# A hybrid diffusion step on one core: waits moved in the expert selection, and gate and activation multiplied into the weights in one operation

## The chip, the cores and the metric

One core of one Trainium2 chip runs the whole step. The metric is device time in microseconds (us), the median of several executions. A difference of about 0.2% (3.9 us here) can be told from none.

## The reference, cut to what matters

One layer on 640 tokens (128 of a prompt, 512 of a latent grid): a state-space and short-convolution mixer, then a product-key retrieval of single-neuron experts (PEER), which takes most of the time. For each token and each of 8 heads, 16 of 16,384 experts are chosen; an expert is a row u of 1024 numbers and a row v of 1024.

```python
s = jnp.einsum("thse,sne->thsn", q, sk)              # q: (128 tokens, 8 heads, 2, 128)
s1, i1 = lax.top_k(s[:, :, 0], 16)
s2, i2 = lax.top_k(s[:, :, 1], 16)
cand = (s1[..., :, None] + s2[..., None, :])         # 16 x 16 sums
top, pos = lax.top_k(cand, 16)
idx = jnp.take_along_axis(cidx, pos, axis=-1)        # cidx = 128 * i1 + i2
gate = jax.nn.softmax(top, axis=-1)
hid = jnp.einsum("thkd,td->thk", expert_u[idx], xb)
act = jax.nn.gelu(hid) * gate
y = jnp.einsum("thk,thkd->td", act, expert_v[idx])
```

## The kernel before

Everything is float32. The tokens are worked in 5 blocks of 128 (block 0 the prompt), each with 8 heads: 40 heads `G` in a row. The table in memory holds u and v side by side, 8 KB an expert.

The 128 tokens of a block stand in 4 groups of 32 (`TG`, `NTG`). A gather fetches, for one head and one k of 16, the rows of 128 expert uses: 128 partitions x 8 KB, 1 MB. Partition 32s + i of gather k belongs to token 32 (k % 4) + i and its choice 4s + k // 4, so that 16 gathers carry the 128 x 16 experts of a head. There are 640 gathers.

The engines' queues are written out by hand and run in order; semaphores tie them.

- POOL issues the gathers (line 1914). Each waits until its row buffer (slot) is free: `v_done` counts the pairs of products that have read it. The slots are 8 for the first 100 gathers and 11 after (`slot_ring`). Ahead of each gather stands a no-op that carries the wait. A head's first gather also waits for `topk_done`, its expert indices.
- VectorE (DVE) runs, for each gather, `dot` (line 1728): the u half times the token's row `h2r`, summed into one number. A dot is two instructions.
- ScalarE (ACT) runs `gelu` on a pair of dots (line 1278).
- VectorE then runs `weigh` for the pair, two dots later: gelu times gate (line 1737, 128x2), then that times `fold` (128x32, ones where partition and token agree) to two matrices of weights 128x32 (line 1740, `wgt`, two pairs of buffers). The first waits for `gelu_done`, the second for `act_done` (the first) and `v_done` (the pair of two before).
- TensorE (PE) runs `add_rows` (line 867): 8 products of the weights with the v halves, which add up in PSUM over the 8 heads of a block.

Between the dots of head G, VectorE does the selection of head G + 1 in stages, one ahead of each dot: `best_keys` (lines 1668 to 1670), `next_keys` (1674, 1675), `best_sums` (1680 to 1683), `next_sums` (1687, 1688), `match_places` (1693 to 1695), `experts_and_gates` (1700 to 1706) and, two dots later, `take_experts` (1712, 1713): TensorE has by then spread indices and gates over the token groups (`spread_experts`, line 853), and VectorE copies the gates to `gate` and the indices to `gidx`, which releases POOL.

Inside a stage a helper, `Chain`, gives each instruction an increment of one semaphore and then waits on VectorE for all of them; with `hold=True` a no-op follows the wait and carries it. So a stage ends with a wait, and the dot behind it stands behind that wait.

During heads 0 to 5 TensorE also computes the mixer of the latent tokens (`latent_front`, lines 938 to 985, a part between every two dots), and VectorE its element work. During heads 6 to 14 it computes the queries of the latent tokens, two blocks of 16 products a head (line 835), which ScalarE copies out (1263), and their scores (844, copied by 1267 to 1270). After head 15 only the experts are left, and at each block's end a residual and a norm.

Of the kernel before, what the change touches and what calls it, by code (L numbers as in the profile page):

```python
# [8 lines left out]
ALU = mybir.AluOpType  # L9
# [34 lines left out]
LATE_AT = 6 * TOPK + 4  # L44
TG = 32
# [33 lines left out]
class Chain:  # L79
# [5 lines left out]
    def __call__(self, *instructions, hold=False):  # L85
        for ins in instructions:
            self.n += 1
            ins.then_inc(self.sem, 1)
        self.eng.wait_ge(self.sem, self.n + self.base)
        if hold:  # L90
            self.eng.nop(nofuse=True)


def build(nc, xT, condT, cols, w_mod, w_u, w_tiles, w_o, ssm, bc, dskip, skT, w_query, table, y_out, st_out, kfull):
    ctx = ExitStack()
    with ctx:
# [250 lines left out]
        act_done = sem("act_done")  # L347
# [156 lines left out]
        def _(pe):  # L504
# [352 lines left out]
            def add_rows(G, g):  # L857
# [563 lines left out]
        def _(dve):  # L1421
# [237 lines left out]
            NT = 25  # L1659

            def best_keys(cl, t):

                if t < NQC:
# [6 lines left out]
                   *[V.match_replace(sc2[:, h, :], m16[:, h, 0:8], src[:, h, :], NEG) for h in range(2)], hold=True)  # L1670

            def next_keys(cl, t):

                cl(*[V.max(m16[:, h, 8:16], sc2[:, h, :]) for h in range(2)], hold=True)
                cl(*[V.max_index(i16[:, h, 8:16], m16[:, h, 8:16], sc2[:, h, :]) for h in range(2)])

            def best_sums(cl, t):

                c2 = cand.rearrange("p (a b) -> p a b", a=TOPK)
                cl(tt(c2, m16[:, 0, :].rearrange("p (a b) -> p a b", b=1).broadcast_to([P, TOPK, TOPK]),  # L1680
                      m16[:, 1, :].rearrange("p (a b) -> p a b", a=1).broadcast_to([P, TOPK, TOPK]), ALU.add), hold=True)
                cl(V.max(top[:, 0:8], cand), hold=True)
                cl(V.max_index(pos[:, 0:8], top[:, 0:8], cand), V.match_replace(cand2, top[:, 0:8], cand, NEG), hold=True)

            def next_sums(cl, t):

                cl(V.max(top[:, 8:16], cand2), ts(small[:, 0:1], top[:, 0:1], -1.0, None, ALU.mult), hold=True)
                V.max_index(pos[:, 8:16], top[:, 8:16], cand2).then_inc(cand_ready, 1)
                dve.wait_ge(cand_ready, t + 1)

            def match_places(cl, t):
# [287 lines left out]
```

## Time and profile before

| | |
|---|---|
| median of 3 runs | 1942.64 us (1942.29 to 1944.19) |
| the profiled execution | 1939.85 us, its span 1938.1 us |
| busy over the span | TensorE 62%, VectorE 73%, ScalarE 19%, POOL 37% |
| moved by DMA | 753.25 MB, 671.13 of them by the gathers; 392 GB/s of memory traffic over the span |
| the chain that ended last | DMA 31%, TensorE 30%, VectorE 26%, issue 11%, ScalarE 2% |

The profile is that of one execution. Its busy time counts work, not waits; the share of an engine is an average over stages with different limits. A chain of waits is followed back from the last instruction: at each step to what released it. L1728 is line 1728 of the kernel; names in a row are the program's (`r` is a large buffer that holds the gathered rows, among others). "128x1024" is partitions x elements. Idle time in brackets is that of the engine ahead of the instruction, with what ended it.

### The profile page before, as it was taken

The page shows a single profiled execution, that of the slowest core. Times are in us where ns is not written, and L with a number is a line of the kernel's source. Part 1 is how long each engine was busy: PE and PEld are TensorE (multiplying, and loading weights), DVE is VectorE, ACT ScalarE, POOL GpSimd, SP SyncE. Part 2 cuts the span into 40 slices and gives each one's busy share as a digit, 9 for nine tenths or more (in the row PEclk, how much of TensorE's full clock was granted, in tenths as well). Part 3 has the DMA queues.
Part 4 walks back from the last instruction along what each step waited for, and adds up shares of the span by engine and source line. Part 5 has one row for each costly group of instructions (what it writes and reads, how often), then busy time and mean ns, then how long its engine had stood idle before and what let it go on. Part 6 is the DMA issues. An engine that isn't in the chain of part 4 may idle for free.

```text
span 1938.1 us, 22600 instructions
## 1 busy us (share of the span) xinstructions
PE 1196.4 (62%) x7716; PEld 473.1 (24%) x7716; DVE 1418.3 (73%) x3894; ACT 373.2 (19%) x845; POOL 720.4 (37%) x666
## 2 busy tenths in 40 slices
PE   6999898999767777774643434453444454444434
PEld 3569643444322322220210000111000010111001
DVE  8968567777766776668777777777777778877775
ACT  5142341221122111111210011121111011111010
POOL 0000233343533433335444444444444444344441
PEclk9999899999878877775655555565555565555555
DMA  9855699999999999999999999999999999999994
GB/s 373 328 200 199 277 391 400 374 414 417 385 421 378 409 421 417 396 397 401 421 421 423 421 421 421 421 421 420 420 418 413 420 410 400 421 419 417 414 416 192
DMA packets 120979, 753.25 MB, mean 389 GB/s; under 512 B 12240, under 2 KB 27856, under 8 KB 33568
## 3 DMA queue, kind: packets, MB, share of 16 engines
q0 software_dynamic: 92160, 671.13, 84.2%
q1 hardware_dynamic: 28704, 80.69, 11.0%
q8 instruction: 60, 0.98, 0.2%
q14 instruction: 55, 0.45, 0.1%
HBM read 749.12 MB, written 11.04 MB: 392 GB/s over the span
## 4 chain that ended last, share of the span: by engine, by line
DMA 31%; PE 30%; DVE 26%; issue 11%; ACT 2%; POOL 0%; SPq 0%; DVEq 0%; POOLq 0%; ACTq 0%
DMA r<-table,gidx 20%; DMA mix_r<-table,gidx 8%; DVE r L1728 8%; PE bank L867 7%; PE bank L835 6%; PE bank L972 3%; PE bank L985 2%; DMA r<-w_u 2%; DVE mix_r L1728 2%; DVE wgt L1740 1%; PE bank L802 1%; PE bank L565 1%; DVE r L1695 1%; DVE i L1669 1%; DVE r L1670 1%
## 5 line engine op out<-in xcount | busy, mean ns | idle before, releaser
L1914 POOL DMA_INDIRECT r<-table,gidx x542 | 604.6, 1115 | 887.8 <-PE bank L867 712.6
L867 PE MATMUL bank<-r,wgt 128*32 128x512 f32 x2168 | 494.0, 914 | 577.4 <-DVE wgt L1740 577.2
L1728 DVE CUSTOM_DVE_ANT_0 r<-r 128x1024 f32<-128x1024 f32 x542 | 659.2, 1224 | 212.8 <-DMA r<-table,gidx 198.8
L867 PEld LDWEIGHTS bank<-r,wgt 128*32 128x32 f32 x2168 | 56.4, 130 | 884.1 <-DVE wgt L1740 844.8
L1278 ACT ACTIVATE r<-r 128x2 f32<-128x2 f32 x320 | 65.1, 204 | 1016.0 <-DVE r L1728 1015.5
L867 PE MATMUL bank<-mix_r,wgt 128*32 128x512 f32 x392 | 131.2, 971 | 123.6 <-DVE wgt L1740 123.6
L1914 POOL DMA_INDIRECT mix_r<-table,gidx x98 | 107.8, 1100 | 138.3 <-PE bank L867 114.7
L1728 DVE CUSTOM_DVE_ANT_0 mix_r<-mix_r,r 128x1024 f32<-128x1024 f32 x98 | 119.6, 1224 | 41.5 <-DMA mix_r<-table,gidx 39.0
L1737 DVE TENSOR_TENSOR r<-r 128x2 f32<-128x2 f32 x320 | 50.3, 157 | 118.9 <-ACT r L1278 118.9
L835 PE MATMUL bank<-hT_r,r 128*128 128x512 f32 x256 | 120.8, 627 | 0.9 <-ACT hT_r L1132 0.9
L1740 DVE TENSOR_TENSOR wgt<-fold,r 128x64 f32<-128x64 f32 x320 | 72.0, 225 | 11.1
L835 PEld LDWEIGHTS bank<-hT_r,r 128*128 128x128 f32 x256 | 50.2, 201 | 75.8 <-issue 75.8
L1278 ACT ACT_TABLE_LOAD x51 | 65.4, 1283 | 0.9
L985 PE MATMUL bank<-mix_r,r 128*128 128x512 f32 x128 | 61.0, 619 | 0.0
L867 PEld LDWEIGHTS bank<-mix_r,wgt 128*32 128x32 f32 x392 | 14.2, 135 | 186.3 <-DVE wgt L1740 178.3
L972 PE MATMUL bank<-hT_r,r 128*128 128x512 f32 x128 | 59.1, 604 | 0.0
L853 PEld LDWEIGHTS bank<-r,ident 128*32 128x32 f32 x1280 | 43.1, 139 | 46.7 <-DVE r L1706 39.9
L1728 DVE DVE_READ_ACCUMULATOR2_ANT r<- 128x1 f32 x640 | 53.0, 83 | 0.0
L1274 ACT ACT_TABLE_LOAD x40 | 51.3, 1283 | 0.7
L892 PE MATMUL bank<-mix_r,modrow 128*128 128x512 f32 x80 | 46.9, 723 | 3.2 <-ACT r L1293 1.9
L853 PE MATMUL bank<-r,ident 128*32 128x8 f32 x1280 | 46.8, 195 | 1.5 <-DVE r L1706 1.5
L1668 DVE MAX8 r<-r 128x8 f32<-128x128 f32 x80 | 19.4, 284 | 23.4 <-ACT r L1270 15.9
(360 smaller groups left out, 1508.1 us busy)
## 6 DMA issues: line engine op xcount, KB each, us to landing
r<-w_mod SPq DMA_DIRECT2D x24, 1024.0 KB, 9.8
r<-wq_heads SPq DMA_DIRECT2D x14, 1024.0 KB, 8.0
r<-table,gidx POOLq DMA_INDIRECT x542, 17.5
wq_heads<-w_query SPq DMA_DIRECT2D x8, 1024.0 KB, 11.6
r<-w_tiles SPq DMA_DIRECT2D x12, 512.0 KB, 8.2
x_r<-w_tiles SPq DMA_DIRECT2D x10, 512.0 KB, 5.9
hT_r<-xT SPq DMA_DIRECT2D x4, 640.0 KB, 6.1
r<-w_u SPq DMA_DIRECT2D x1, 2048.0 KB, 30.4
```

Source lines behind the costliest of these rows:

```text
L835: last = mm(bank[2 + h][:, :], wqb[:, k, h * P:(h + 1) * P], hT[:, k, CTX:T], start=(k == 0), stop=(k == KD - 1))
L853: last = mm(bank[3][TG * s:TG * s + TG, 8 * tg:8 * tg + 8], ident[:, TG * tg:TG * tg + TG], gi[:, :, 4 * s:4 * s + 4], start=True, stop=True)
L867: last = mm(bank[ACC[b % 2][h]][to:to + TG, :], wgt[:, g % 2, e, :], rows[SLOT[G * TOPK + k]][:, D + h * 512:D + (h + 1) * 512], start=(G ...
L892: last = mm(bank[at[h]][:, :], modrow[:, tg // 2, tg % 2 * P:(tg % 2 + 1) * P], h2tok[:, 512 * h:512 * h + 512], start=True, stop=True)
L972: last = mm(bank[(4, 5, 7)[r]][:, :], wtl[(tile + 2) % 3][:, k, :], hT[:, k, CTX:T], start=(k == 0), stop=(k == KD - 1))
L985: last = mm(bank[OUT_BANK[m % 3]][:, :], woA[:, m % 4, k, :], mixl[:, k, :], start=(k == 0), stop=(k == KD - 1))
L1274: A(e16, top, ACT.Exp, bias=small[:, 0:1], accum_out=small[:, 1:2]).then_inc(exp_done, 1)
L1278: A(gel[:, par, 2 * g:2 * g + 2], hid[:, par, 2 * g:2 * g + 2], ACT.Gelu_apprx_tanh).then_inc(gelu_done, 1)
L1728: V.tensor_tensor_reduce(row, row, h2r[tg], 1.0, 0.0, ALU.mult, ALU.add, hid[:, par, k:k + 1]).then_inc(dot_done, 1)
L1737: wl(tt(a, a, gate[:, par, 2 * g:2 * g + 2], ALU.mult))
L1740: tt(wgt[:, g % 2, :, :], fold[:, :].rearrange("p (a m) -> p a m", a=1).broadcast_to([P, 2, TG]), a.rearrange("p (g m) -> p g m", m=1).bro ...
L1914: G_.indirect_dma_start(rows[SLOT[j]], None, table, bass.IndirectOffsetOnAxis(gidx[:, e, k:k + 1], 0)).then_inc(row_in[SLOT[j]], 16)
```

## The change

`Chain` learns to put its increments without waiting (`wait=False`), and to wait later (`wait()`). The stages of the selection now wait at the start of the next stage for what the last one computed, behind the dot, and two no-ops in front of a dot and one between two steps go. Line 1694's two conversions of the key indices become one product with a column pair (128, 1), `key_step`. The sum over places signals TensorE by itself (`gi_ready` counts two a head).

In `weigh` the two steps become: below head 16 (`SPREAD_AT`), two instructions, each `fold` times gelu times gate with a column of 128 as scalar; from head 16 on, one product of 128x64 of gelu and `spread_gates`. The latter are `fold` times gate for all 16 k of a head, a product of 128x512 that stands in `take_experts` in place of the copy to `gate`, ahead of the copy of the indices. The weights get 6 pairs of buffers, and `weigh` no longer waits for `v_done`. POOL's no-op ahead of each gather goes; the gather carries its wait itself.

```diff
     def __call__(self, *instructions, hold=False, wait=True):
...
-        self.eng.wait_ge(self.sem, self.n + self.base)
+        if wait:
+            self.wait()
         if hold:
             self.eng.nop(nofuse=True)
+    def wait(self):
+        self.eng.wait_ge(self.sem, self.n + self.base)
...
             def best_keys(cl, t):
...
-                   *[V.match_replace(sc2[:, h, :], m16[:, h, 0:8], src[:, h, :], NEG) for h in range(2)], hold=True)
+                   *[V.match_replace(sc2[:, h, :], m16[:, h, 0:8], src[:, h, :], NEG) for h in range(2)], wait=False)
             def next_keys(cl, t):
+                cl.wait()
                 cl(*[V.max(m16[:, h, 8:16], sc2[:, h, :]) for h in range(2)], hold=True)
-                cl(*[V.max_index(i16[:, h, 8:16], m16[:, h, 8:16], sc2[:, h, :]) for h in range(2)])
+                cl(*[V.max_index(i16[:, h, 8:16], m16[:, h, 8:16], sc2[:, h, :]) for h in range(2)], wait=False)
...
             def match_places(cl, t):
+                dve.wait_ge(cand_ready, t + 1)
...
-                   ts(i12[:, 0, :], i16[:, 0, :], float(NKEY), None, ALU.mult), V.tensor_copy(i12[:, 1, :], i16[:, 1, :]))
+                   tt(i12, i16[:, :, :], key_step, ALU.mult))
...
             def experts_and_gates(cl, t, par):
+                cl.wait()
                 cl(tt(e4, e4, i12.rearrange("p (k h) j -> p k h j", k=1).broadcast_to([P, TOPK, 2, TOPK]), ALU.mult))
-                if t:
-                    dve.wait_ge(gi_mm, t)
-                cl(V.tensor_reduce(gi[:, 1, :], eq.rearrange("p (k x) -> p k x", k=TOPK), AX.X, ALU.add))
+                V.tensor_reduce(gi[:, 1, :], eq.rearrange("p (k x) -> p k x", k=TOPK), AX.X, ALU.add).then_inc(gi_ready, 1)
...
             def take_experts(cl, t, par):
...
-                cl(V.tensor_copy(gate[:, par, :].rearrange("p (k g) -> p k g", g=NTG), out[:, 0]))
+                if t < SPREAD_AT:
+                    cl(V.tensor_copy(gate[:, par, :].rearrange("p (k g) -> p k g", g=NTG), out[:, 0]))
+                else:
+                    cl(tt(spread_gates[:, par].rearrange("p (s g) m -> p s g m", g=NTG),
+                          fold[:, :].rearrange("p (s g m) -> p s g m", s=1, g=1).broadcast_to([P, NTG, NTG, TG]),
+                          bank[3][:, 0:2 * TOPK].rearrange("p (g a s m) -> p a s g m", g=NTG, a=2, m=1)[:, 0].broadcast_to([P, NTG, NTG, TG]), ALU.mult))
                 V.tensor_copy(gidx[:, par, :].rearrange("p (k g) -> p k g", g=NTG), out[:, 1]).then_inc(topk_done, 1)
...
             def weigh(G, par, g):
                 n = NPR * G + g
-                wl = Chain(dve, act_done, n)
                 dve.wait_ge(gelu_done, n + 1)
-                a = gel[:, par, 2 * g:2 * g + 2]
-                wl(tt(a, a, gate[:, par, 2 * g:2 * g + 2], ALU.mult))
-                if n >= 2:
-                    dve.wait_ge(v_done, 2 * (n - 1))
-                tt(wgt[:, g % 2, :, :], fold[:, :].rearrange("p (a m) -> p a m", a=1).broadcast_to([P, 2, TG]),
-                   a.rearrange("p (g m) -> p g m", m=1).broadcast_to([P, 2, TG]), ALU.mult).then_inc(wgt_ready, 1)
+                if G < SPREAD_AT:
+                    for e in range(2):
+                        k = 2 * g + e
+                        last = stt(pair_weights(n)[:, e, :], fold[:, :], gel[:, par, k:k + 1], gate[:, par, k:k + 1].broadcast_to([P, TG]), ALU.mult, ALU.mult)
+                else:
+                    last = tt(pair_weights(n), spread_gates[:, par, 2 * g:2 * g + 2, :],
+                              gel[:, par, 2 * g:2 * g + 2].rearrange("p (e m) -> p e m", m=1).broadcast_to([P, 2, TG]), ALU.mult)
+                last.then_inc(wgt_ready, 1)
...
-                    pool.nop(nofuse=True)
                     G_.indirect_dma_start(rows[SLOT[j]], None, table,
```

VectorE's order, at the first stage of the selection of head 23 (`ISA` is a dot and its second instruction; `i` the key indices, `row_in3` a slot's landing), before:

```order
L1669 MAX_INDEX i<-r 128x8
L1670 MATCH_REPLACE r<-r 128x128 x2
L1728 ISA r<-r 128x1024 [waits topk_seq,row_in3]
L1728 ISA r 128x1
L1737 TENSOR_TENSOR r<-r 128x2 [waits gelu_done]
L1740 TENSOR_TENSOR wgt<-fold,r 128x64 [waits v_done,act_done]
L1674 MAX r<-r 128x8 x2
```

and now:

```order
L1680 MAX_INDEX i<-r 128x8
L1681 MATCH_REPLACE r<-r 128x128 x2
L1747 ISA r<-r 128x1024 [waits row_in3]
L1747 ISA r 128x1
L1759 TENSOR_TENSOR wgt<-x_r,r 128x64 [waits gelu_done]
L1686 MAX r<-r 128x8 [waits topk_seq]
L1686 MAX r<-r 128x8
```

The wait for the stage's own results has moved from the dot to the next stage's first MAX, and one weighing instruction stands where two stood.

VectorE's order where the same head takes its indices (the rows around `take_experts`; `bank` is PSUM), before:

```order
L1728 ISA r<-r 128x1024 [waits row_in7]
L1728 ISA r 128x1
L1712 COPY r<-bank 128x16 [waits gi_mm]
L1713 CAST gidx<-bank 128x16 [waits topk_seq]
L1728 ISA r<-r 128x1024 [waits row_in0]
```

and now:

```order
L1747 ISA r<-r 128x1024 [waits row_in7]
L1747 ISA r 128x1
L1728 TENSOR_TENSOR x_r<-fold,bank 128x512 [waits gi_mm]
L1731 CAST gidx<-bank 128x16 [waits topk_seq]
L1747 ISA r<-r 128x1024 [waits row_in0]
```

The indices, which release POOL, still come second; what stands ahead of them is 128x512 in place of 128x16.

## Rows read from the trace of the kernel before

**Rows 1.** busy time by stage (windows; PE PEld DVE ACT POOL, TensorE clock, DMA share, GB/s)

```profile
215.00:510.00 295.00, 271.68 (x1385) 130.74 (x1386) 202.14 (x548) 75.09 (x141) 108.86 (x98) 0.98 0.99 398
510.00:904.00 394.00, 274.47 (x1320) 100.20 (x1323) 276.77 (x782) 76.95 (x178) 160.66 (x147) 0.74 0.99 403
904.00:1921.00 1017.00, 452.39 (x2566) 101.27 (x2560) 759.84 (x2113) 144.46 (x348) 442.68 (x395) 0.54 1.00 414
```

**Rows 2.** chain that ended last, 560 to 850 us, shares by line

```profile
by line: PE bank L835 30.4%; issue 14.9%; DVE r L1728 11.2%; PE bank L867 7.6%; PE bank L844 4.6%; DVE mix_r L1728 2.4%; DVE wgt L1740 2.1%; PE bank L892 2.0%; DVE r L1695 1.7%; DVE r L1703 1.7%; DVE r L1700 1.7%; DVE i L1669 1.3%; ACT r L1
```

**Rows 3.** the same chain in order of time: start us, us, what

```profile
676.90 7.06 PE bank L835 x16
...
853.09 8.42 PE bank L835 x16
...
862.51 7.06 PE bank L835 x16
```

**Rows 4.** DMA queues, 676.9 to 853.1 us: packets, MB, share of 16 engines

```profile
q1 hardware_dynamic: 1616, 4.72, 7.1%
```

**Rows 5.** timeline of DVE, dots of late heads: start us, us, what [idle before]

```profile
1380.08 1.23 DVE L1728 CUSTOM_DVE_ANT_0 r<-r 128x1024 f32<-128x1024 f32 x1 [1.23 <-DMA r<-table,gidx]
...
1382.56 1.23 DVE L1728 CUSTOM_DVE_ANT_0 r<-r 128x1024 f32<-128x1024 f32 x1 [0.92 <-DMA r<-table,gidx]
...
1386.02 1.23 DVE L1728 CUSTOM_DVE_ANT_0 r<-r 128x1024 f32<-128x1024 f32 x1 [2.23 <-DMA r<-table,gidx]
```

**Rows 6.** DMA queues, 1382.5 to 1386 us

```profile
q14 instruction: 1, 0.01, 0.6%
```

**Rows 7.** DMA queues, 930 to 1922 us

```profile
q14 instruction: 29, 0.24, 0.1%
```

**Rows 8.** the page: busy time with instruction counts, and an instruction queue

```profile
PE 1196.4 (62%) x7716; PEld 473.1 (24%) x7716; DVE 1418.3 (73%) x3894; ACT 373.2 (19%) x845; POOL 720.4 (37%) x666
...
q8 instruction: 60, 0.98, 0.2%
```

**Rows 9.** timeline of DVE, a late selection among dots

```profile
1517.13 0.27 DVE L1670 MATCH_REPLACE8 r<-r 128x128 f32<-128x128 f32 x1
1517.55 1.23 DVE L1728 CUSTOM_DVE_ANT_0 r<-r 128x1024 f32<-128x1024 f32 x1
...
1518.70 0.15 DVE L1737 TENSOR_TENSOR r<-r 128x2 f32<-128x2 f32 x1
1518.89 0.22 DVE L1740 TENSOR_TENSOR wgt<-fold,r 128x64 f32<-128x64 f32 x1
1519.03 0.48 DVE L1674 MAX8 r<-r 128x8 f32<-128x128 f32 x2
...
1519.96 0.29 DVE L1675 FIND_INDEX8 i<-r 128x8 uint32<-128x128 f32 x1
1520.28 1.23 DVE L1728 CUSTOM_DVE_ANT_0 r<-r 128x1024 f32<-128x1024 f32 x1
...
1527.25 0.25 DVE L1693 TENSOR_SCALAR ab<-pos 128x16 uint32<-128x16 uint32 x2
```

**Rows 10.** DVE groups by shape: xcount | busy us, mean ns | idle before

```profile
L1695 DVE TENSOR_TENSOR r<-ab,iota 128x512 f32<-128x512 uint32 x40 | 27.7, 693 | 1.4
...
L1706 DVE TENSOR_SCALAR r<-r,small 128x16 f32<-128x16 f32 x40 | 9.4, 234 | 1.4
...
L1694 DVE TENSOR_SCALAR r<-i 128x16 f32<-128x16 uint32 x40 | 6.8, 169 | 0.0
...
L1740 DVE TENSOR_TENSOR wgt<-fold,r 128x64 f32<-128x64 f32 x320 | 72.0, 225 | 11.1
...
L1434 DVE SCALAR_TENSOR_TENSOR sv<-sv 128x32 f32<-128x32 f32 x1 | 0.2, 191 | 0.0
```

**Rows 11.** source view of the gathers, line 1914

```profile
DMA to landing us min/median/max: 6.0/17.5/21.2
```

**Rows 12.** waits: who waited for whom, us in total, times, longest

```profile
POOL r L1914 <- DVE gidx L1713: 70.9, 10, 49.4
```

More of the change, by code:

```diff
@@ L44 @@
 LATE_AT = 6 * TOPK + 4
+SPREAD_AT = 2 * HEADS
 TG = 32
@@ L83, in __init__, with __call__ @@
         self.eng, self.sem, self.n, self.base = eng, sem, 0, base
-    def __call__(self, *instructions, hold=False):
+    def __call__(self, *instructions, hold=False, wait=True):
         for ins in instructions:
@@ L233, in build, with pair_weights @@
         gidx = sb("gidx", [P, 2, TOPK], U32)
+        spread_gates = part(x_r, 0, 2 * TOPK * TG).rearrange("p (a k m) -> p a k m", a=2, k=TOPK)
+        late_weights = cond[:, :, :].rearrange("p (s e) m -> p s e m", e=2)
+        def pair_weights(n):
+            return wgt[:, n % 6] if n % 6 < 2 else late_weights[:, n % 6 - 2]
         def col(a, n=1):
@@ L866, in add_rows @@
                         to = TG * ((k + 2 * h) % NTG)
-                        last = mm(bank[ACC[b % 2][h]][to:to + TG, :], wgt[:, g % 2, e, :], rows[SLOT[G * TOPK + k]][:, D + h * 512:D + (h + 1) * 512],
+                        last = mm(bank[ACC[b % 2][h]][to:to + TG, :], pair_weights(NPR * G + g)[:, e, :], rows[SLOT[G * TOPK + k]][:, D + h * 512:D + (h + 1) * 512],
                                   start=(G % HEADS == 0 and k < NTG), stop=(G % HEADS == HEADS - 1 and k >= TOPK - NTG))
@@ L1677, in best_sums @@
             def best_sums(cl, t):
                 c2 = cand.rearrange("p (a b) -> p a b", a=TOPK)
+                cl.wait()
                 cl(tt(c2, m16[:, 0, :].rearrange("p (a b) -> p a b", b=1).broadcast_to([P, TOPK, TOPK]),
-                      m16[:, 1, :].rearrange("p (a b) -> p a b", a=1).broadcast_to([P, TOPK, TOPK]), ALU.add), hold=True)
+                      m16[:, 1, :].rearrange("p (a b) -> p a b", a=1).broadcast_to([P, TOPK, TOPK]), ALU.add))
                 cl(V.max(top[:, 0:8], cand), hold=True)
-                cl(V.max_index(pos[:, 0:8], top[:, 0:8], cand), V.match_replace(cand2, top[:, 0:8], cand, NEG), hold=True)
+                cl(V.max_index(pos[:, 0:8], top[:, 0:8], cand), V.match_replace(cand2, top[:, 0:8], cand, NEG), wait=False)
@@ L1685, in next_sums, with match_places @@
             def next_sums(cl, t):
+                cl.wait()
                 cl(V.max(top[:, 8:16], cand2), ts(small[:, 0:1], top[:, 0:1], -1.0, None, ALU.mult), hold=True)
                 V.max_index(pos[:, 8:16], top[:, 8:16], cand2).then_inc(cand_ready, 1)
+            def match_places(cl, t):
                 dve.wait_ge(cand_ready, t + 1)
-            def match_places(cl, t):
                 cl(ts(ab[:, :, 0], pos[:, :], 4, None, ALU.logical_shift_right), ts(ab[:, :, 1], pos[:, :], 15, None, ALU.bitwise_and),
-                   ts(i12[:, 0, :], i16[:, 0, :], float(NKEY), None, ALU.mult), V.tensor_copy(i12[:, 1, :], i16[:, 1, :]))
+                   tt(i12, i16[:, :, :], key_step, ALU.mult))
@@ L1695, in match_places @@
                 cl(tt(e4, ab[:, :, :].rearrange("p k (h j) -> p k h j", j=1).broadcast_to([P, TOPK, 2, TOPK]),
-                      iota[:, :].rearrange("p (k h j) -> p k h j", k=1, h=1).broadcast_to([P, TOPK, 2, TOPK]), ALU.is_equal))
+                      iota[:, :].rearrange("p (k h j) -> p k h j", k=1, h=1).broadcast_to([P, TOPK, 2, TOPK]), ALU.is_equal), wait=False)
             def experts_and_gates(cl, t, par):
+                cl.wait()
                 cl(tt(e4, e4, i12.rearrange("p (k h) j -> p k h j", k=1).broadcast_to([P, TOPK, 2, TOPK]), ALU.mult))
-                if t:
-                    dve.wait_ge(gi_mm, t)
@@ L1818, in _ @@
             cl = Chain(dve, topk_seq)
+            dve.wait_ge(dm_ready, 1)
+            cl(V.memset(dcol[:, 0:1], float(NKEY)), V.memset(dcol[:, 1:2], 1.0), wait=False)
             for n in range(5):
```

10 lines of the change are left out of this document (5 added, 5 removed).

## The prediction

> **What bounds the kernel now.** I read the windows by stage first. The 640 gathers of 1 MB (rows of the expert table) start at about 215 us, and from there three stages differ [rows 1]. From 215 to 510 us (heads 0 to 5, eight slots) TensorE is busy 271.7 of 295 us: its queue of projections is the bound, and 23.3 us are left idle. From 510 to 904 us (heads 6 to 14) it is busy 274 of 394 us and VectorE 277: neither is full. From 904 us on (heads 15 to 39) VectorE is busy 760 of 1017 us and the DMA engines are full (share 1.00, 414 GB/s).
>
> The middle stage is a loop of computation. The chain that ended last holds no DMA there: it is TensorE's query products (line 835), VectorE's dots (L1728), selection and weighing, and the time put down to "issue" [rows 2]. Two blocks of 16 products stand one after the other in every head, the first starting at 676.90 and, four heads later, at 853.09 us [rows 3]: 176.2/4 = 44.05 us a head. After the second block VectorE works through the selection without a pause, and the next head's blocks wait for it. DMA is close behind: 64 gathers at 2.48 us (below) are 158.7 us, the weights' and outputs' queue takes 7.1% of 176.2 = 12.5 us [rows 4], so 5.0 us are left over in four heads, 1.25 a head.
>
> In the late stage a dot starts whenever a gather lands: 1380.08, then 1382.56, a pace of 2.48 us [rows 5]. The third dot there comes at 1386.02, 3.46 us after the second and after 2.23 us of idle: 0.98 us late. In that stretch one packet of an instruction queue moved [rows 6]; in all 29 of them did from 930 to 1922 us [rows 7], 0.24 MB/29 = 8 KB each. The other instruction queue carried 0.98 MB in all, and TensorE has 2 x 7716 instructions [rows 8]: 64 bytes each, so that queue is TensorE's and 8 KB are 128 instructions of the other engines. VectorE shows 2113 instructions in the late stage [rows 1], 85 in each of 25 heads; with the 20 stand-alone waits and no-ops that the code issues in a head (the views leave them out) it is 105, and 24 heads x 105/128 = 19.7 blocks. POOL (two instructions a gather) makes 6 and ScalarE (348/128) 3 of the 29. So code loading delays the gathers that it runs beside.
>
> **The change, part by part.**
>
> *Moved waits in the selection.* A plain pair overlaps: the MAX8 at 1519.03 starts 0.08 us before the weighing ahead of it ends (1518.89 + 0.22). After a wait it does not: the FIND_INDEX8 ends at 1520.25 and the dot starts at 1520.28. After a wait and a no-op the gap is 0.15 us (1517.40 to 1517.55) [rows 9]. The change takes two such no-ops and waits away in front of a dot (2 x 0.23), three plain waits in front of a dot and one behind the reduction (4 x 0.11), one no-op between two steps (about 0.1), and one of four small conversions (a start every 0.08 us by the pair of 0.25 us that lasts 171 ns each) [rows 9]. Sum: 0.46 + 0.44 + 0.1 + 0.08 = 1.1 us a head. What waited behind these waits on VectorE was a dot whose row is long there in the first two stages. The waits come back at the head of the next stage, behind a dot of 1.23 us, and have been met by then: nothing.
>
> Here a rule speaks against the change. The Trainium skill (VectorE: DVE Perf Modes, section The DRAIN you can't avoid) says that the pipeline flush between two operations cannot be skipped by leaving semaphores out, "the semaphore costs nothing extra here". By it this term would be 0 and the sum 9.6 us smaller; the 0.08 us overlap against the 0.03 us gap speak for the row.
>
> *Weighing below head 16.* Before, 0.15 and 0.22 us, 0.41 us from first start to end [rows 9]. Now two SCALAR_TENSOR_TENSOR of 128x32 with a column as scalar. Without one it took 191 ns; a column adds 234 - 169 = 65 ns by TENSOR_SCALAR [rows 10], so about 256 ns each. Between 0.27 us (191 ns and 0.08 us behind each other) and 0.51 us (no overlap) I take no change; ends per head -1.1 and +0.8 us. The wait for v_done ahead of the second product goes; the idle time before that product is 11.1 us over 320 of them, 35 ns each [rows 10], a plain wait's gap, so v_done held nothing and the four added buffers are worth nothing.
>
> *Weighing from head 16.* One product of 0.22 us in place of 0.41 saves 8 x 0.19 = 1.5 us of VectorE a head; the laid-out gates cost 0.69 us (a 128x512 operation, L1695) in place of a copy of 128x16, some 0.17 us as L1694 [rows 10], 0.52 us a head, and stand ahead of the expert indices. VectorE waits for DMA here, so both are worth 0; the cover is the queue of gathers (17.5 us from issue to landing at the median, 6.0 when it is empty) [rows 11]. POOL waited only ten times for indices, 70.9 us with the first, of 49.4, among them [rows 12].
>
> *POOL's no-op* ahead of each gather: 0, POOL is busy 443 of 1017 us [rows 1]; bounds 0 to 0.1 us a head where a slot is late.
>
> *First selection, tail.* The first runs alone on VectorE: three no-ops of 0.1 us go, and half of it shows behind TensorE. The last weighing is 0.2 us shorter. Together 0.4 us (0 to 0.6).
>
> *Fewer instructions.* From head 16, 8 products, 8 second waits, 3 no-ops, 5 other stand-alone waits and 1 conversion go: 25 of 105. 24 x 80/128 = 15.0 blocks in place of 19.7. At 0.98 us [rows 5] that is 4.6 us. Lower end 0 (the step had another cause); upper end 7.6 us if POOL's blocks, which halve from 6 to 3, cost as much. I take VectorE's alone, since its blocks are the frequent ones.
>
> This is the second place where a rule says otherwise: the Trainium skill (Runtime: NRT & Kernel Launch, section Instruction fetch mechanics) has blocks of 16 KB and calls the cost of a boundary "mostly hidden". By it this term would be 0. The trace has 8 KB blocks outside TensorE and a step of 0.98 us.
>
> **Sum.** Middle stage, heads 6 to 14: 1.1 us a head of the chain, but DMA allows only 1.25 less its own steps (88/128 x 0.98 = 0.67 us a head), 0.58. Between 0.58 and 1.1, I take 0.8: 9 x 0.8 = 7.2 us (ends 2.5 and 10.8). First stage: TensorE covers most; half of that per head, 6 x 0.4 = 2.4 us (ends 0 and 4.5). Late stage 4.6 (0 to 7.6), edges 0.4. Sum 14.6 us. The profiled execution took 1939.85 us, which gives 1925.2; the median of the runs is 2.8 us above it, so 1942.6 - 14.6 = **1928.0 us**.
>
> **The rivals.**
> 1. Moved waits buy nothing, as in a flush that is paid anyway, or the middle stage is already DMA's. Only code loading and edges stay: 1942.6 - 5.0 = 1937.6 us. For it: 5.0 us of spare DMA time in four heads are few. Against: no DMA in the chain [rows 2]. Chance 0.13. The rule of the DRAIN section of the Trainium skill would give this.
> 2. Code loading is no cause of the late steps, the selection is as forecast: 1942.6 - 10.0 = 1932.6 us. Against: [rows 5, 6]. Chance 0.17. The rule on instruction fetch of the Trainium skill would give this.
> 3. Both: no change, 1942 us, chance 0.08. That compiled code keeps the waits in some other form is here too, with 0.02 more.
> 4. Slower: the laid-out gates stand ahead of the indices, every head from 16 on gets its first gather 0.52 us later, and the gathers run dry at each boundary: 24 x 0.52 = 12.5 us; with the waits worth nothing, 1942.6 + 12.5 - 4.6 = 1950.5 us. It decides only if the landing time falls from 17.5 towards 6.0 us at the boundaries [rows 11]; the selection's 1.1 us also outweigh 0.52. Chance 0.05.
>
> **How the numbers follow.** The forecast has 0.55, the rivals 0.13, 0.17, 0.10 and 0.05. The range: all terms at their best ends are 4.5 + 10.8 + 7.6 + 0.6 = 23.5 us, 1919; at the other side it reaches to the first rival, 1938, and so holds the first two and leaves out the others (0.15) and a little beyond the low end. A measurement here can tell some 0.2% (3.9 us) from no change. Faster by more: 0.55 + 0.17 + most of 0.13 = 0.84; the same: 0.11; slower: 0.05.
>
> **What would show it.** Right: blocks of the middle stage less than 43.5 us apart; a dot starting before the operation ahead of it ends, where a wait stood; some 21 packets in the late instruction queue where 29 stood (VectorE 15, POOL 3, ScalarE 3); a late pace of 2.48 us as before, with fewer steps of 0.98. Wrong: blocks still 44 us apart (waits are free, or DMA bounds), as many or as long steps, POOL waiting for indices in most late heads with landing times well below 17 us, or two weighing operations that take more than 0.5 us.

## The result, and the profile after

The changed kernel takes 1922.02 us (median of 6 runs, 1920.48 to 1926.08) where the kernel before, on the same chips, takes 1943.41 (6 runs, 1938.34 to 1945.52). The ratio is 0.9899, 95% interval 0.9884 to 0.9914: 1.0% faster, 21.4 us between the medians. The forecast of 1928.0 us was 6 us too high, and the time lies inside the range.

The two profiled executions differ by less, 1938.1 and 1920.1 us of span, since that of before ran below its median and that of the change at its median. These 18.0 us can be divided by the dots. The timeline of VectorE, before: dot 96 (the last of head 5), dot 240 (the last of head 14) and dot 640 (the last of all).

```profile
511.41 1.22 DVE L1728 CUSTOM_DVE_ANT_0 r<-r 128x1024 f32<-128x1024 f32 x1
...
904.16 1.28 DVE L1728 CUSTOM_DVE_ANT_0 r<-r 128x1024 f32<-128x1024 f32 x1 [0.85 <-DMA r<-table,gidx]
...
1920.97 1.23 DVE L1728 CUSTOM_DVE_ANT_0 r<-r 128x1024 f32<-128x1024 f32 x1 [0.89 <-DMA r<-table,gidx]
```

The same three dots in the changed kernel, where the dot stands in line 1747:

```profile
508.08 1.22 DVE L1747 CUSTOM_DVE_ANT_0 r<-r 128x1024 f32<-128x1024 f32 x1
...
892.76 1.23 DVE L1747 CUSTOM_DVE_ANT_0 r<-r 128x1024 f32<-128x1024 f32 x1 [0.93 <-DMA r<-table,gidx]
...
1903.17 1.23 DVE L1747 CUSTOM_DVE_ANT_0 r<-r 128x1024 f32<-128x1024 f32 x1 [1.09 <-DMA r<-table,gidx]
```

Dot 96 is 3.3 us earlier, dot 240 11.4, dot 640 17.8. So the first stage gave 3.3 us (forecast 2.4, and 0.4 for the edges), the middle stage 8.1 (7.2), the late stage 6.4 (4.6), and what follows the last dot 0.2.

The windows by stage answer to [rows 1]; the columns are the same. The second and third are set to the stages as they now lie. The first begins 5 us ahead of the first gather (215.58 us) and so holds other work than that of [rows 1]; windows that can be compared stand in the section on why the prediction was right.

```profile
210.00:505.00 295.00, 274.62 (x1517) 134.26 (x1509) 202.10 (x551) 79.07 (x148) 109.34 (x98) 0.98 0.98 397
505.00:893.00 388.00, 274.91 (x1337) 101.31 (x1337) 275.91 (x776) 76.90 (x178) 178.21 (x149) 0.76 1.00 412
893.00:1903.00 1010.00, 453.33 (x2561) 104.49 (x2560) 729.08 (x1897) 144.58 (x348) 429.54 (x394) 0.54 1.00 416
```

TensorE and VectorE do the same work in the middle stage as before, in 388 us instead of 394, and the DMA engines, 0.99 busy there before, are now full (412 GB/s where 403 stood). In the late stage VectorE has 216 instructions fewer in the rows.

The chain from 560 to 850 us, against [rows 2], and two first query blocks four heads apart (they stand in line 846 now), against [rows 3]:

```profile
by line: PE bank L846 33.5%; DVE r L1747 19.3%; PE bank L878 8.2%; DVE mix_r L1747 4.7%; PE bank L855 4.1%; DVE cond L1757 2.8%; issue 2.0%; PE bank L903 2.0%; DVE r L1709 1.7%; DVE r L1716 1.7%; DVE r L1715 1.5%; DVE i L1687 1.5%; DVE i L1
...
669.22 7.06 PE bank L846 x16
...
841.22 8.92 PE bank L846 x16
```

"Issue", time in which the engine waited for nothing that the profile shows, falls from 14.9% to 2.0% of the chain. That is 37 us of 290, while the 6.6 heads in them got 7 us shorter, so most of the fall is only booked elsewhere: before, about 1 us of many dots stood under "issue", and the dots' share rises from 13.6% to 24.0%. One such dot before (VectorE's timeline), and the piece of the chain that lies inside it:

```profile
698.53 1.23 DVE L1728 CUSTOM_DVE_ANT_0 r<-r 128x1024 f32<-128x1024 f32 x1
...
698.67 1.01 issue
```

The gain is read from the query blocks: a head takes 172.0/4 = 43.0 us where it took 44.05.

Where a wait stood in front of a dot, the dot now overlaps the operation ahead of it (VectorE's timeline in a middle head): the MATCH_REPLACE8 ends at 695.85 us and the dot starts at 695.76, against a gap of 0.15 us in [rows 9].

```profile
695.44 0.41 DVE L1696 MATCH_REPLACE8 r<-r 128x256 f32<-128x256 f32 x1
695.76 1.22 DVE L1747 CUSTOM_DVE_ANT_0 r<-r 128x1024 f32<-128x1024 f32 x1
```

The late instruction queue (918 to 1904 us) has 22 packets where [rows 7] has 29; the forecast was 21.

```profile
q14 instruction: 22, 0.18, 0.0%
```

The prices of the new operations, by shape: the small weighing operation (two a pair), the late weighing, and the product that lays the gates out.

```profile
L1757 DVE SCALAR_TENSOR_TENSOR cond<-fold,r 128x32 f32<-128x32 f32 x168 | 34.8, 248 | 71.5 <-ACT r L1289 71.5
...
L1759 DVE TENSOR_TENSOR cond<-x_r,r 128x64 f32<-128x64 f32 x128 | 28.2, 220 | 0.0
...
L1728 DVE TENSOR_TENSOR x_r<-fold,bank 128x512 f32<-128x512 f32 x24 | 16.4, 682 | 0.0
```

They were estimated at 256, 220 and 690 ns. POOL waited for indices 17 times, 53.5 us with the first (10 times, 70.9 us, in [rows 12]), and a gather lands 18.7 us after its issue at the median (17.5 in [rows 11]): the gathers did not run dry.

```profile
POOL r L1935 <- DVE gidx L1731: 53.5, 17, 48.6
```

```profile
DMA to landing us min/median/max: 5.6/18.7/21.1
```

### The profile page after: what moved, and what is told of

The parts are those of the page before. It is cut to its first block, busy times and chain, and to the rows that moved or that the text cites. A ratio compares the mean times of both kernels' runs of the same rounds, so it can differ in the third digit from the quotient of the medians.

```text
span 1920.1 us, 21154 instructions
## 1 busy us (share of the span) xinstructions
PE 1194.3 (62%) x7716; PEld 475.8 (25%) x7716; DVE 1382.6 (72%) x3664; ACT 373.5 (19%) x845; POOL 725.1 (38%) x666
## 4 chain that ended last, share of the span: by engine, by line
DMA 43%; PE 28%; DVE 23%; issue 2%; POOL 1%; ACT 1%; SPq 0%; DVEq 0%; POOLq 0%; ACTq 0%
DMA r<-table,gidx 31%; DVE r L1747 9%; DMA mix_r<-table,gidx 8%; PE bank L878 7%; PE bank L846 6%; PE bank L983 3%; DMA r<-w_mod 3%; DVE mix_r L1747 2%; PE bank L996 2%; PE bank L813 1%; POOL r L1935 1%; PE bank L962 1%; PE bank L855 1%; DVE i L1680 1%; PE bank L788 1%
## 5 line engine op out<-in xcount | busy, mean ns | idle before, releaser
L878 PE MATMUL bank<-r,cond 128*32 128x512 f32 x1432 | 327.2, 911 | 370.4 <-DVE cond L1759 295.2
L878 PE MATMUL bank<-r,wgt 128*32 128x512 f32 x736 | 166.8, 921 | 194.1 <-DVE wgt L1759 145.8
L878 PEld LDWEIGHTS bank<-r,cond 128*32 128x32 f32 x1432 | 37.1, 129 | 572.0 <-DVE cond L1759 437.2
L878 PE MATMUL bank<-mix_r,cond 128*32 128x512 f32 x264 | 91.1, 994 | 80.7 <-DVE cond L1759 63.4
L878 PEld LDWEIGHTS bank<-r,wgt 128*32 128x32 f32 x736 | 18.9, 130 | 295.3 <-DVE wgt L1759 214.3
L1757 DVE SCALAR_TENSOR_TENSOR cond<-fold,r 128x32 f32<-128x32 f32 x168 | 34.8, 248 | 71.5 <-ACT r L1289 71.5
L878 PE MATMUL bank<-mix_r,wgt 128*32 128x512 f32 x128 | 40.2, 930 | 38.2 <-DVE wgt L1759 35.6
L1757 DVE SCALAR_TENSOR_TENSOR wgt<-fold,r 128x32 f32<-128x32 f32 x88 | 18.3, 249 | 41.3 <-ACT r L1289 41.3
## 6 DMA issues: line engine op xcount, KB each, us to landing
r<-table,gidx POOLq DMA_INDIRECT x542, 18.7
```

The lines of the kernel that those rows point to most:

```text
L878: last = mm(bank[ACC[b % 2][h]][to:to + TG, :], pair_weights(NPR * G + g)[:, e, :], rows[SLOT[G * TOPK + k]][:, D + h * 512:D + (h + 1) * ...
L1757: last = stt(pair_weights(n)[:, e, :], fold[:, :], gel[:, par, k:k + 1], gate[:, par, k:k + 1].broadcast_to([P, TG]), ALU.mult, ALU.mult)
```

## The experiments

Each kernel was timed against the kernel before on the same chip. The stages are read from the same three dots, in one profiled execution each. "Against" is the median's distance to that of before on the same chip; dots in us.

| kernel | median, against before | ratio, 95% interval | dot 96 | dot 96 to 240 | dot 240 to 640 |
|---|---|---|---|---|---|
| before | | | 511.4 | 392.8 | 1016.8 |
| the change | 1922.0, -21.4 | 0.9899, 0.9884 to 0.9914 | 508.1 | 384.7 | 1010.4 |
| e1 moved waits | 1925.8, -16.9 | 0.9914, 0.9897 to 0.9930 | 507.2 | 387.4 | 1012.8 |
| e2 fused weighing | 1936.2, -6.4 | 0.9970, 0.9958 to 0.9981 | 511.4 | 393.1 | 1013.4 |
| e3 no POOL no-op | 1942.2, +1.3 | 1.0007, 0.9998 to 1.0016 | 511.8 | 395.3 | 1017.2 |
| e4 25 idle late | 1929.4, -13.3 | 0.9939, 0.9920 to 0.9957 | 507.0 | 387.6 | 1015.8 |
| e5 54 idle late | 1932.7, -10.0 | 0.9953, 0.9937 to 0.9970 | 504.0 | 388.2 | 1020.6 |
| e6 no laid-out gates | 1925.8, -15.1 | 0.9916, 0.9901 to 0.9930 | 505.6 | 388.6 | 1012.1 |
| e7 met waits | 1922.1, -18.8 | 0.9899, 0.9882 to 0.9915 | 505.7 | 385.6 | 1012.1 |
| e8 POOL idle x4 | 1923.3, -17.7 | 0.9913, 0.9900 to 0.9927 | 504.5 | 388.3 | 1011.2 |
| e9 POOL idle x8 | 1926.8, -15.0 | 0.9920, 0.9905 to 0.9936 | 506.8 | 387.6 | 1013.2 |
| e10 unmet waits | 1932.2, -9.6 | 0.9949, 0.9934 to 0.9964 | 506.9 | 395.5 | 1011.8 |
| e11 weighing on ScalarE | 1922.2, -19.5 | 0.9896, 0.9880 to 0.9913 | 506.5 | 388.4 | 1010.6 |

One execution scatters: where the code up to dot 240 is that of the change (the change, e4 to e6, e8, e9, e11), dot 240 comes between 892.1 and 894.9 us, the first stage and the middle one making up for each other; where VectorE's and POOL's late code is that of the change (the change, e7, e10), the late stage takes 1010.4 to 1012.1 us.

**e1: the moved waits alone.** The selection's stages and `Chain` as in the change; `weigh`, the copy to `gate`, the weight buffers and POOL's no-op as before. Its edits to the selection are all those of the change, the merged conversion (0.08 of the 1.1 us a head) among them; one of them:

```diff
             def next_keys(cl, t):
+                cl.wait()
                 cl(*[V.max(m16[:, h, 8:16], sc2[:, h, :]) for h in range(2)], hold=True)
-                cl(*[V.max_index(i16[:, h, 8:16], m16[:, h, 8:16], sc2[:, h, :]) for h in range(2)])
+                cl(*[V.max_index(i16[:, h, 8:16], m16[:, h, 8:16], sc2[:, h, :]) for h in range(2)], wait=False)
```

> The kernel before with the moved waits of the selection alone (weighing, gates and POOL's no-op as before). Theory (the forecast): the middle heads 6 to 14 get some 7 us shorter, as in the changed kernel, the first stage 2 to 4 us, and the late stage 1.7 us (9 of 105 VectorE instructions a head fewer, 1.7 blocks at 0.98 us): 11 to 13 us below before, query blocks of the middle stage less than 43.5 us apart. Rival 1 (moved waits buy nothing): 2 to 3 us below before, query blocks still 44 us apart. Rival 2 (code loading costs nothing): 9 to 11 us below, with nothing in the late stage.

16.9 us below before, most of the whole change, where 11 to 13 were expected; by the profiled executions it is 13.2 (1939.85 to 1926.65). The first stage gave 4.2 us, the middle 5.3, the late one 4.0. Rival 1 falls with this. The late gain is more than the 1.7 us of two packets fewer (27 stood there); the rest of it, 2.3 us, is not explained.

**e2: the fused weighing alone.** `weigh`, `take_experts` and the six buffers as in the change, of which this is the late half; the selection and POOL as before.

```diff
-                wl(tt(a, a, gate[:, par, 2 * g:2 * g + 2], ALU.mult))
...
+                    last = tt(pair_weights(n), spread_gates[:, par, 2 * g:2 * g + 2, :],
+                              gel[:, par, 2 * g:2 * g + 2].rearrange("p (e m) -> p e m", m=1).broadcast_to([P, 2, TG]), ALU.mult)
```

> The kernel before with the fused weighing, laid-out gates and six weight buffers alone (the selection's waits and POOL's no-op as before). Theory: two operations for two below head 16 leave the middle stage within 1 us a head of before, I take no change; from head 16 on 16 of 105 VectorE instructions a head go, 3.0 blocks fewer at 0.98 us: 3 us below before, all of it in the late stage. Rival 1 (not the selection's waits but the weighing shortened the middle heads): 8 to 13 us below before, blocks of the middle stage less than 43.5 us apart. Rival 2 (code loading costs nothing): as before within 1 us.

6.4 us below before by the medians, 3.2 by the profiled executions, for 3 expected; the rest of the 6.4 shows in no stage. The first two stages stay as they were, within 0.4 us, and the late stage gives 3.4 us for 26 packets where 29 stood. So the weighing is worth nothing where the forecast said so; the waits shortened the middle stage.

**e7 and e10: what a wait in front of a dot costs.** Both put the same 45 instructions in the same places of the changed kernel. In e7 the wait is for a signal long met, in e10 for the operation just ahead.

```diff
+                    if 6 <= G < 15 and k < 5:
+                        dve.wait_ge(dm_ready, 1)
+                        dve.nop(nofuse=True)
                     dot(G, e, k)
```

```diff
+                    if 6 <= G < 15 and k < 5:
+                        if k == 3:
+                            dve.wait_ge(cand_ready, t + 1)
+                        else:
+                            cl.wait()
+                        dve.nop(nofuse=True)
                     dot(G, e, k)
```

> The changed kernel with one wait that is long met, carried by a no-op, put ahead of each of the dots 0 to 4 in heads 6 to 14 alone (45 in all; every other edit stays). Theory (a wait in front of a dot has a price of its own, 0.23 us with a no-op): 9 x 5 x 0.23 = 10.4 us slower than the changed kernel if all five dots lie on the chain, some 10 us below before, with the query blocks of the middle stage 44 us apart again. At the price of a plain wait, 0.11 us, 5 us slower, 16 us below before. Rival 1 (waits are free, other edits shortened the stage): as the changed kernel, 21 us below before, blocks 43.0 us apart.

> As the kernel with one wait and no-op ahead of dots 0 to 4 in heads 6 to 14, the same 45 instructions in the same places, but each now waits for the operation just ahead of it (the stage's last one) instead of a signal long met. Theory (what costs is not the waiting instruction but that the operation ahead has to end before the dot starts): gaps of 0.15 us in front of these dots where they overlapped by 0.08, 5 x 0.23 = 1.15 us a head, 9 heads: 10 us slower than with met waits, some 10 us below before, query blocks 44 us apart. Rival 1 (such waits cost nothing) or the middle stage bound by DMA: as with met waits, some 19 to 21 us below before, blocks 43.1 us apart.

e7 takes 1922.1 us, as the change (against before on its own chip it gains 2.6 us less, too near to tell from none): my theory for it was wrong as I had put it, a wait in front of a dot has no price of its own. e10 takes 1932.2, 10 us more than e7 (9.2 by the distances to before), all of it between dots 96 and 240 (395.5 us against 385.6). The same dot of one selection in VectorE's timeline, e7:

```profile
690.59 0.28 DVE L1681 MATCH_REPLACE8 r<-r 128x128 f32<-128x128 f32 x1
690.78 1.21 DVE L1747 CUSTOM_DVE_ANT_0 r<-r 128x1024 f32<-128x1024 f32 x1
```

and e10:

```profile
695.03 0.28 DVE L1681 MATCH_REPLACE8 r<-r 128x128 f32<-128x128 f32 x1
695.45 1.23 DVE L1747 CUSTOM_DVE_ANT_0 r<-r 128x1024 f32<-128x1024 f32 x1
```

In e7 the dot starts 0.09 us before the operation ahead of it ends, with wait and no-op between them; in e10 0.14 us after. The difference, 0.23 us, is the price that the forecast took for a wait with a no-op; 9 x 5 x 0.23 = 10.4 us were expected and 10 measured. The scores of the middle heads (line 855, TensorE's timeline), four heads apart, are 172.5 us from each other in e7, 43.1 us a head:

```profile
685.80 2.05 PE L855 MATMUL bank<-sk,r 128*128 128x128 f32 x16
...
858.34 2.05 PE L855 MATMUL bank<-sk,r 128*128 128x128 f32 x16
```

and 179.0 us in e10, 44.8 a head:

```profile
690.24 2.05 PE L855 MATMUL bank<-sk,r 128*128 128x128 f32 x16
...
869.27 2.05 PE L855 MATMUL bank<-sk,r 128*128 128x128 f32 x16
```

**e4 and e5: instruction blocks put back.** Idle instructions, a wait long met with a no-op, which e7 shows to cost VectorE nothing, in heads 16 to 39, where VectorE waits for gathers. e4 has 25 a head (`k in (10, 11, 12, 13, 14)` and `range(5)`), e5 54:

```diff
                     dot(G, e, k)
+                    if G >= SPREAD_AT and k in (9, 10, 11, 12, 13, 14):
+                        for _ in range(9):
+                            dve.wait_ge(dm_ready, 1)
+                            dve.nop(nofuse=True)
```

> The changed kernel with 25 idle instructions (a wait that is long met, carried by a no-op) put back on VectorE in each head from 16 on, five behind each of the dots 10 to 14 of a head, where no stage of the selection stands. Theory (code loading): 24 x 25 / 128 = 4.7 blocks more, at 0.98 us each 4.6 us slower than the changed kernel, so some 16 us below before; five packets more in the late instruction queue. Rival 2 (code loading costs nothing; VectorE has room there): as the changed kernel, some 21 us below before, with the same five packets more.

> The same with 54 idle instructions in each head from 16 on, nine behind each of the dots 9 to 14. Theory: 24 x 54 / 128 = 10.1 blocks more, 9.9 us slower than the changed kernel, some 11 us below before, and more than one late step of about 0.98 us a head. Rival 2: as the changed kernel, some 21 us below before. A third reading, that VectorE's own time shows there (54 x about 0.1 us a head): up to 24 x 5.4 = 130 us slower than the changed kernel, with VectorE without idle time between the dots.

The late stage takes 5.3 us (e4) and 10.2 us (e5) longer than in the change's profile, or 4.3 and 9.2 against the mean of the three kernels with the same late code for VectorE and POOL (the change, e7, e10: 1011.4 us). The late instruction queue of e4 (920 to 1912 us) and e5 (920 to 1914 us) has 27 and 32 packets, 5 and 10 more than the change:

```profile
q14 instruction: 27, 0.22, 0.1%
```

```profile
q14 instruction: 32, 0.26, 0.1%
```

So a block of VectorE costs 0.9 to 1.1 us, and rival 2 falls. By the medians e4 is 7.3 us slower than the change and e5 10.7 (8.1 and 11.4 by the distances to before). In e5's VectorE timeline such steps come 15 or 16 dots apart, about one a head, as 80 + 54 = 134 instructions a head and 128 a block make it:

```profile
1436.06 1.22 DVE L1747 CUSTOM_DVE_ANT_0 r<-r 128x1024 f32<-128x1024 f32 x1
1439.42 1.22 DVE L1747 CUSTOM_DVE_ANT_0 mix_r<-mix_r,r 128x1024 f32<-128x1024 f32 x1 [0.34 <-DMA mix_r<-table,gidx]
1441.90 1.23 DVE L1747 CUSTOM_DVE_ANT_0 mix_r<-mix_r,r 128x1024 f32<-128x1024 f32 x1 [1.24 <-DMA mix_r<-table,gidx]
...
1476.71 1.22 DVE L1747 CUSTOM_DVE_ANT_0 r<-r 128x1024 f32<-128x1024 f32 x1
1480.06 1.23 DVE L1747 CUSTOM_DVE_ANT_0 r<-r 128x1024 f32<-128x1024 f32 x1 [0.33 <-DMA r<-table,gidx]
```

From 1439.42 to 1480.06 are 16 dots in 40.64 us, 16 x 2.48 and 0.96 more. After a step the dots go on at 2.48 us and wait for DMA again: the landings themselves are late. A VectorE that alone had paused would find the next rows landed and catch up.

**e8 and e9: the same for POOL.** Four (e8) and eight (e9) idle instructions ahead of each gather from head 16 on.

```diff
+                    if G >= SPREAD_AT:
+                        for _ in range(4):
+                            pool.wait_ge(topk_done, 1)
+                            pool.nop(nofuse=True)
                     G_.indirect_dma_start(rows[SLOT[j]], None, table,
```

> The changed kernel with four idle instructions on POOL (a wait that is long met, carried by a no-op) ahead of each gather from head 16 on: 64 more a head, 24 x 64 / 128 = 12 blocks more in the late instruction queue, now POOL's. If every block of the queue costs the gathers the same 0.98 us: 12 us slower than the changed kernel, some 9 us below before. If only VectorE's do (the value that the forecast took): as the changed kernel, 21 us below before, with 12 packets more.

> The changed kernel with eight idle instructions on POOL ahead of each gather from head 16 on: 24 x 128 / 128 = 24 blocks more for POOL, 27 in all, where VectorE has 15. Theory A (each engine's blocks delay one of the 16 DMA engines among which a gather is split, and the most delayed one sets the pace; 12 blocks more left POOL at 15, as VectorE): POOL's blocks now decide, 27 - 15 = 12 blocks at 0.98 us, 11 to 12 us slower than the changed kernel, some 8 us below before. Theory B (POOL's blocks are free, VectorE's alone cost): as the changed kernel, 18 to 21 us below before. Theory C (POOL itself becomes late): slower with longer idle time of the gathers' queue and shorter landing times.

The blocks are there, 34 packets in e8 (920 to 1905 us) and 46 in e9 (920 to 1909 us), 12 and 24 more than in the change:

```profile
q14 instruction: 34, 0.28, 0.1%
```

```profile
q14 instruction: 46, 0.38, 0.1%
```

but e8 stays within 1.2 us of the change (by the distances to before 3.7, too near to tell from none), and e9's late stage is 2.8 us longer than the change's and 1.8 us longer than the mean of the three, its median 4.8 us above (4.6 above e11's, on the same chip). Theory A at 0.98 us a block, by which e9 should have lost 11 to 12 us, falls. Theory B, by which POOL's blocks are free, does not hold either. In e8 the steps stand at the same dots as in the change; many of the added packets fall beside VectorE's, and those that stand alone, as at dots 480 and 632, make none. In e9 the steps up to dot 328 are those of the change, but from dot 436 on they stand at POOL's packets. VectorE's timeline, dots 478 to 480, 492 and 493:

```profile
1496.77 1.23 DVE L1747 CUSTOM_DVE_ANT_0 r<-r 128x1024 f32<-128x1024 f32 x1 [1.06 <-DMA r<-table,gidx]
1499.90 1.23 DVE L1747 CUSTOM_DVE_ANT_0 r<-r 128x1024 f32<-128x1024 f32 x1 [1.90 <-DMA r<-table,gidx]
1502.38 1.23 DVE L1747 CUSTOM_DVE_ANT_0 r<-r 128x1024 f32<-128x1024 f32 x1 [1.10 <-DMA r<-table,gidx]
...
1532.14 1.23 DVE L1747 CUSTOM_DVE_ANT_0 r<-r 128x1024 f32<-128x1024 f32 x1 [1.11 <-DMA r<-table,gidx]
1535.27 1.23 DVE L1747 CUSTOM_DVE_ANT_0 r<-r 128x1024 f32<-128x1024 f32 x1 [1.89 <-DMA r<-table,gidx]
```

The steps here are 3.13 us, 0.65 late, and 14 dots apart, as POOL's nine instructions a gather and 128 a block make it. One packet of the late instruction queue moved at the first step (1495 to 1500 us), and one at the second (1531 to 1535 us), where the change has none. A third, VectorE's, lies between them, at dot 484 (1512 to 1515 us), as in the change:

```profile
q14 instruction: 1, 0.01, 0.4%
...
q14 instruction: 1, 0.01, 0.5%
...
q14 instruction: 1, 0.01, 0.7%
```

Yet in e9 the 12 dots from 1502.38 to 1532.14 us take 29.76 us, 12 x 2.48: VectorE's block costs nothing there. In the change the same 12 dots (480 to 492) take 30.80 us, 1.04 more:

```profile
1498.95 1.23 DVE L1747 CUSTOM_DVE_ANT_0 r<-r 128x1024 f32<-128x1024 f32 x1 [1.12 <-DMA r<-table,gidx]
...
1529.75 1.22 DVE L1747 CUSTOM_DVE_ANT_0 r<-r 128x1024 f32<-128x1024 f32 x1 [1.12 <-DMA r<-table,gidx]
```

The same holds at VectorE's packets at dots 554, 581 and 610: a step in the change, none in e9. So the two engines' delays do not add up; they run beside each other, and the larger sets the pace. That fits Theory A with 0.65 us for a block of POOL. As an estimate from these steps, POOL's 27 blocks make 27 x 0.65 = 17.6 us and VectorE's 15 make 15 x 0.98 = 14.7; the 2.9 us between them are near the 1.8 to 2.8 measured. In e8 POOL's 15 make 9.8 us, less than VectorE's, and cost nothing. Why a block of POOL delays less is left open, and that each engine's blocks hold up another DMA engine is not shown: the views don't show which one fetches them.

**e3: POOL's no-op alone** taken from the kernel before.

```diff
-                    pool.nop(nofuse=True)
```

> The kernel before without POOL's no-op ahead of each gather, nothing else. Forecast: 0 (within 1 us of before). If POOL's blocks cost as VectorE's do: three blocks fewer in the late stage, 3 us below before; if the no-op held a gather back wherever a slot is late, up to 1 us more in the middle stage.

+1.3 us, interval of the ratio 0.9998 to 1.0016: nothing, as forecast.

**e6: the changed kernel without laid-out gates.**

```diff
-SPREAD_AT = 2 * HEADS
+SPREAD_AT = 40
```

> The changed kernel with two scalar_tensor_tensor operations a pair in every head, the gates never laid out. From head 16 on 8 instructions a head more on VectorE: 24 x 8 / 128 = 1.5 blocks, 1.5 us slower than the changed kernel by code loading, some 19 us below before. If laid-out gates are worth something by VectorE's time (1.5 us a head less 0.5): up to 24 us slower, no gain left. If they delay the indices: 12 us faster than the changed kernel.

The late stage is 0.7 us longer than the mean of the three, and the median 3.7 us above that of the change with intervals that overlap: too near to tell 1.5 us from none. The two larger answers are excluded; VectorE's own time there is worth nothing, and the gates' place ahead of the indices costs nothing that can be seen.

**e11: the late weighing on ScalarE**, in an attempt to beat the change.

```diff
                 A(gel[:, par, 2 * g:2 * g + 2], hid[:, par, 2 * g:2 * g + 2], ACT.Gelu_apprx_tanh).then_inc(gelu_done, 1)
+                if G >= SPREAD_AT:
+                    n = NPR * G + g
+                    if g == 0:
+                        act.wait_ge(topk_done, G + 1)
+                    act.wait_ge(gelu_done, n + 1)
+                    for e in range(2):
+                        k = 2 * g + e
+                        last = A(pair_weights(n)[:, e, :], spread_gates[:, par, k, :], ACT.Copy, scale=gel[:, par, k:k + 1])
+                    last.then_inc(wgt_ready, 1)
```

(`weigh` returns at once from head 16 on, and `take_experts` waits for the weights of two heads before.)

> The changed kernel with the weighing from head 16 on moved to ScalarE: two scaled copies a pair there behind the gelu, in place of one product on VectorE; VectorE loses 8 products a head and gains one wait, 73 of 80 instructions. If VectorE's blocks alone set the late pace: 24 x 7 / 128 = 1.3 blocks fewer, 1.3 us faster than the changed kernel. If ScalarE's (3 blocks more) cost as well: 1.7 us slower. If the weights come later and slots with them: no change while the landing time stays near 19 us.

1922.2 us, as the change; the late stage 1010.6. The 1.3 us cannot be told from none. No kernel here beats the change.

## Why the prediction was right

**Moved waits.** 1.1 us a head on VectorE's chain was right in its size and its cause: 0.23 us is the price of a dot that may not start before the operation ahead has ended (e10), and a wait that has been met is free (e7), which is what "the waits come back behind a dot, and have been met by then: nothing" needs. The rule of the Trainium skill that I had set against it (VectorE: DVE Perf Modes, section The DRAIN you can't avoid: "the semaphore costs nothing extra here") does not hold here: 45 waits on the operation just ahead cost 10 us (e10). The waits of e7, which cost nothing, had been met.

**The middle stage** gave 8.1 us in the change's profile and 4.2 to 7.1 in the other kernels with the same moved waits there (e1, e4 to e6, e7 with its met waits, e8, e9, e11), in the mean of all nine 5.4 us, or 6.4 against the mean of before, e2 and e3; 7.2 was forecast, between what DMA allows and what the chain gives, and is rather too high. That DMA is next shows in the share of 1.00, and in the four heads of the query blocks: 64 x 2.48 = 158.7 us of gathers and 6.9% of 172.0, 11.9 us, of the other queue leave 1.4 us, where 5.0 were left before.

```profile
q1 hardware_dynamic: 1616, 4.72, 6.9%
```

(DMA queues of the change, 669.2 to 841.2 us.)

**The first stage** was undersized. "TensorE covers most; half of that per head" gave 2.4 us; the change's profile shows 3.3, and the other kernels with moved waits have dot 96 between 504.0 and 507.2 us, 4.2 to 7.4 us earlier than before. Part of this scatter is when the first rows land: the first dot starts at 221.64 us before, at 223.10 in the change and between 220.65 and 222.84 in the others. From there to dot 96 the stage takes 289.8 us before, 289.6 in e2 and e3, 285.0 in the change and 282.8 to 285.8 in the others with moved waits: 3.9 to 7.0 us less, in the mean 5.3, and in eight kernels of ten more than the upper end of 4.5. This is the step that was mis-sized most, and it made up for the middle stage: up to dot 240 the forecast has 10.0 us with the edges, the change's profile 11.4 and the other kernels with the same moved waits 9.5 to 12.9. That the two errors offset each other is luck.

The cover was smaller than I took it to be, because TensorE itself waits for VectorE there. The windows from the first dot to dot 96, before and now, and TensorE's waits for VectorE's weights in them (us in total, times, longest):

```profile
221.64:511.41 289.77, 266.74 (x1376) 128.47 (x1374) 203.52 (x552) 72.73 (x138) 104.51 (x94) 0.98 0.99 399
...
PE bank L867 <- DVE wgt L1740: 20.2, 14, 3.3
```

```profile
223.10:508.08 284.98, 265.32 (x1376) 127.91 (x1374) 201.62 (x545) 72.73 (x138) 104.78 (x93) 0.98 0.99 404
...
PE bank L878 <- DVE cond L1757: 10.6, 8, 2.4
PE bank L878 <- DVE wgt L1757: 6.2, 5, 3.0
```

Of TensorE's 23.0 us of idle time before, 20.2 are waits for VectorE's weights; in the change 16.8 of 19.7 are. How the moved waits shorten the stage by 5 us is not settled by this: e2 and e3, whose stage is as long as before, have 17.5 us of these waits.

**Weighing**, 0 below head 16 and 0 in VectorE's time above: right (e2, e6). Two operations of 248 ns stand where 0.15 and 0.22 us stood, and a pair takes 0.41 us from start to end, as before (VectorE's timeline of the change).

```profile
696.90 0.41 DVE L1757 SCALAR_TENSOR_TENSOR cond<-fold,r 128x32 f32<-128x32 f32 x2
```

**Code loading.** 0.98 us for each of VectorE's blocks: right (e4, e5). The late pace is 2.48 us as before. What the dots that wait for DMA take beyond 2.483 us each, from dot 257 on, is 22.7 us before and 17.2 in the change, and it comes in steps. Of 17 in the change 14 stand at packets that keep their dots when POOL's code alone grows (e9), so VectorE's, and three where a block's output leaves. POOL's blocks at nothing was right for this change, in which they are fewer than VectorE's, and for the reason given, that VectorE's are the frequent ones; it is no general rule (e9). The late stage gave 6.4 us in the change's profile; its mean of three, 1011.4 us, against before and e3 (1016.8 and 1017.2) gives 5.6, for 4.6 forecast. The rule on instruction fetch of the Trainium skill (Runtime: NRT & Kernel Launch, section Instruction fetch mechanics), "mostly hidden", does not hold for VectorE's blocks here; POOL's were hidden in e8 and not in e9.

**The sum.** 18.0 us in the profiled executions, for 14.6 forecast: 1.8 us of the difference in the late stage, and 1.6 in the first two and the tail. The other 2.6 us of the 6 come from the medians: I started from 1942.6, 2.8 us above before's profiled execution, and the change's median is that of its own.

## What to carry to other kernels

On VectorE a wait costs what it keeps from overlapping: move a wait for the operation just ahead behind independent work, here 0.23 us each, and leave met waits alone, they are free. Where a stream of DMA is full, count the instructions of the engine whose code is loaded beside it: here 128 of VectorE's cost the stream about 1 us, idle ones too. Where several engines' code is loaded, look at the one that loses most: here POOL's blocks cost nothing while VectorE's lost more, and 0.65 us each when they had become the more frequent. Before trusting a cover, look at the idle time that the covering engine has left, and at whom it waits for in it.

## What the runs showed of the hardware

Instruction blocks of VectorE, 10 packets more, took 9.2 to 10.2 us from a full stream of gathers (e5). Twelve of POOL's took nothing (e8). With 24 the steps became POOL's, of 0.65 us, and VectorE's were no longer seen: together some 2 us (e9). Delays of two engines' code loading that cover each other were not expected. And an idle instruction on VectorE (a met wait with a no-op) hid wholly behind the operation ahead of it: 45 on the chain of the middle stage changed nothing (e7).
